# Expert inputs of a mixture layer: rows scattered by expert before, rows stored in token order and fetched by a table after

## The chip, the cores and the metric

One Trainium2 chip, one core of it. The metric is the device time of one execution in microseconds (us); shorter is better. The kernel before took 1490.29 us (median of three runs, 1489.02 to 1490.43).

## The reference, cut to what matters

A decoder trunk of two layers runs over 576 tokens (512 of a prompt, 64 of eight samples) with 1024 features, all in float32. Layer 0 mixes tokens by a gated delta rule, layer 1 by a complex state-space scan, and each is followed by a hierarchical mixture of experts:

```python
g_idx = argmax(t @ w_rg + b_rg)                      # one of 4 groups
le = (t @ w_re + b_re).reshape(-1, 4, 4)[g_idx]      # the 4 experts of that group
top_p, top_i = top_k(softmax(le), 2)                 # two experts for each token
comb = sum(one_hot(4 * g_idx + top_i) * top_p / sum(top_p) * p_group)
hid = silu(t @ w1[e]) * (t @ w3[e])                  # for each of 16 experts, 256 wide
out = sum_e (hid * comb[:, e]) @ w2[e]
```

The kernel computes only the two chosen experts of each token: 1152 pairs of token and expert in each layer.

## The kernel before, in words

The five instruction streams (PE, DVE, ACT, POOL, SP) are written out by hand with semaphores; nothing reorders them. SP issues nearly all loads and stores from one queue (q1 in the profile), POOL issues the indirect transfers and a few stores from another (q0). Weights pass through a ring of six slots of 1 MB.

A mixture layer goes as follows. The normalised tokens lie transposed in `hT`. PE computes the router's logits (L1093, L1103) and turns the tokens back into rows (L1115), which ACT copies into `htok` (part of `big`, L1469) in five tiles of 128 tokens. DVE picks the two experts of each token in a chain of some forty short steps on one tile, `extra` (L2171 to L2227). PE ranks the tokens of an expert by products with a triangle of ones (L1120, L1123). DVE turns rank and expert into a row number in a sorted array and casts it to `row_of` (L2228): 16 chunks of 128 rows, one for each expert, and up to 8 overflow chunks for experts with more than 128 tokens (`over`, `n_over`).

`scatter` (L2497) lets POOL write the rows of `htok` to these places of the array `xs` in HBM, ten indirect writes for a layer. SP waits for all ten (`scattered`, L542), loads chunks 0 and 1 into the two buffers `xc` (part of `yT`, L543), and in the loop over pairs of experts loads the next chunk as soon as a buffer has been read (`xt_full`, L553), then the next weights (L556, L558, L562), and stores the expert's output rows to `ys` (L565). PE turns a chunk (L1130), ACT copies it out (L1478, L1486), PE computes the hidden layer (L1139), ACT and DVE gate it (L1483, L2250), PE computes the outputs (L1147). In PE's stream the transposes of the next chunk stand between hidden layer and outputs of this one. For an overflow chunk SP loads three weights and then the chunk (L577, L580), and PE waits for all four. At the end POOL gathers each token's two output rows (L2524), DVE weights and adds them (L2287).

Unused rows of a chunk must not hold arbitrary bits, so the kernel fills `xs` with zeros early in layer 0 (L605, three stores of 4 MB from `S`), and the overflow part of `ys` as well (L608, two of 2 MB).

In layer 0 POOL has one more task, `turns` (L2529): a table of rotations for the scan of layer 1, built in `hT` by doubling in six rounds (L2549 to L2554, the width doubles from round to round) and then stored to HBM (L2555, 2 MB). It stands after the scatter in POOL's stream.

```python
            scatter(0)
            turns()
            gather(0)
```

Of the kernel before, what the change touches and what calls it, by code (L numbers as in the profile page):

```python
# [55 lines left out]
IDENT, TRIU, TRIU8, ONES8, MISC, SEL = 0, 1, 2, 3, 4, 5  # L56
N_CONST = 6
# [9 lines left out]
def constant_masks():  # L67
# [16 lines left out]
    misc = np.where((i >= 96) & (i < 112), j % 16 == i - 96, misc)  # L84
    sel = np.where(i < 32, (j % 32 // 8 == 1) & (i == 8 * (j // 32) + j % 8), i == 64)
    m = [i == j, i >= j, (i >= j) & same, same, misc, sel]
# [53 lines left out]
def trunk(nc, d, o, book):  # L140
    units = ring_units()
    unit_no = {u: n for n, u in enumerate(units)}
    with ExitStack() as ctx:
# [38 lines left out]
        over = ctx.enter_context(nc.sbuf_tensor("over", [P, 9], I32))  # L182
        S = sb("S", [P, H, P])
# [113 lines left out]
        s1 = [zflat[:, 2 * D + 2 * P * (2 + i):2 * D + 2 * P * (3 + i)] for i in range(2)]  # L297
        rt = extra[:, 0, :]
# [5 lines left out]
        xs_chunks, ys_chunks = (v.rearrange("(c p) n -> c p n", p=P) for v in (xs, ys))  # L304
# [19 lines left out]
        at8_stored, blocks8_in = sem("at8_stored"), sem("blocks8_in")  # L324
# [3 lines left out]
        inverse8_ready, inverse8_stored, mt8_in = sem("inverse8_ready"), sem("inverse8_stored"), sem("mt8_in")  # L328
# [7 lines left out]
        zero_ready, zeros_stored = sem("zero_ready"), sem("zeros_stored")  # L336
        one_hots_ready = sem("one_hots_ready")
        routed = sem("routed")
        overflow_known = sem("overflow_known")
        scattered = sem("scattered")  # L340
# [8 lines left out]

        over_loaded = [[sem(f"over_loaded{p}{l}") for l in range(2)] for p in range(2)]  # L350
# [100 lines left out]
        def ur(k, t, n):  # L451
# [22 lines left out]
               "row": rx[:, 681:691].rearrange("p (k t) -> p k t", k=TOP), "one": rx[:, 691:707]}  # L474
# [14 lines left out]
        def _(sp):  # L489
# [45 lines left out]
            def moe_loads(layer):  # L535
# [33 lines left out]
                def overflow_load(j, p, again=False):  # L569

                    with sp.If(n_over > j):
# [8 lines left out]
                        sp.dma_start(xc[p], xs_chunks[j + E]).then_inc(over_loaded[p][layer], 16)  # L580
# [20 lines left out]
            sp.wait_ge(zero_ready, 1)  # L601
# [1844 lines left out]
        def _(pool):  # L2446
# [49 lines left out]

            def scatter(layer):  # L2497

                pool.wait_ge(routed, layer + 1)
                if layer == 0:  # L2500
                    pool.wait_ge(zeros_stored, 80)
                for t, c0, n in tiles:
# [165 lines left out]
```

## Time and profile before

| | |
|---|---|
| median of three runs | 1490.29 us (1490.43, 1490.29, 1489.02) |
| span of the profiled execution, first to last instruction | 1490.8 us (no other time is given for this execution; 0.5 us above the median) |
| busy: PE / DVE / ACT / POOL | 87% / 43% / 24% / 10% |
| mean granted TensorE clock, as a share of 2.4 GHz | 0.918 |
| moved by DMA | 305.5 MB, 205 GB/s over the span |
| loop over experts, layer 0 and layer 1 | about 651 to 845 us and 1210 to 1404 us |
| overflow chunks (stores L2520) | none in layer 0, two in layer 1 |

The profile is one execution seen by the hardware profiler. Its page gives busy times by engine and by group of instructions; the trace behind it gives the timeline (each instruction's start and length), the chain of waits that ended last, windows (busy time in a stretch, granted clock, DMA) and the DMA transfers with their times to landing. PE has a clock that the chip grants: 1.00 stands for 2.4 GHz, 0.50 for 1.2 GHz.

### The profile page before, as it was taken

Reading aid. Unit: us, or ns where it says so; the run is one execution under the profiler, and the core shown is the slowest. Engines: PE = TensorE matmul, PEld = TensorE weight load, DVE = VectorE, ACT = ScalarE, POOL = GpSimd, SP = SyncE. Lnnn points to the kernel's source line nnn. Section 1 sums busy time; section 2 is a strip of 40 time slices with the busy share of each in tenths; the row PEclk is TensorE's granted clock in tenths of the full one; section 3 lists DMA queues with packets and bytes.
Section 4 is the critical chain, followed back from the end, with each engine's and each line's share of the span. In section 5 each row is a group of like instructions: output and inputs, shape, how many; then the busy total and the mean of one; then the engine's idle time right before and its main releaser. Section 6 shows DMA issues by size and latency. Waiting matters only on the chain. (4 is left out here: it accounts for less than half of the span.)

```text
span 1490.8 us, 22600 instructions
## 1 busy us (share of the span) xinstructions
PE 1298.3 (87%) x9262; PEld 1062.0 (71%) x9262; DVE 639.8 (43%) x1120; ACT 351.9 (24%) x451; POOL 145.7 (10%) x268
## 2 busy tenths in 40 slices
PE   5999999999998899549999669989999549999854
PEld 4787787777788777348887557887777348887734
DVE  3668777586623435601111179874111601111107
ACT  3445454343111300401111062201001501111003
POOL 0111121210000000083000110100000020000011
PEclk9899999999899899769999869969999869999986
DMA  8556656962122412569999462698312069999824
GB/s 343 222 217 275 245 205 257 367 251 59 44 45 73 156 29 65 197 231 392 359 354 357 159 254 59 118 191 242 113 57 75 12 229 341 353 360 351 301 91 149
DMA packets 113491, 305.50 MB, mean 205 GB/s; under 512 B 40512, under 2 KB 66880, under 8 KB 89600
## 3 DMA queue, kind: packets, MB, share of 16 engines
q1 hardware_dynamic: 107728, 282.31, 53.6%
q0 software_dynamic: 5680, 22.02, 4.2%
q8 instruction: 60, 0.98, 0.3%
q14 instruction: 23, 0.19, 0.0%
HBM read 241.07 MB, written 63.23 MB: 204 GB/s over the span
## 5 line engine op out<-in xcount | busy, mean ns | idle before, releaser
L834 PE MATMUL acc<-hT,ring 128*128 128x288 f32 x1280 | 322.0, 412 | 7.7 <-DVE hT L1802 7.7
L834 PEld LDWEIGHTS acc<-hT,ring 128*128 128x128 f32 x1280 | 243.6, 192 | 80.1 <-issue 15.2
L1139 PEld LDWEIGHTS acc<-zT,ring 128*128 128x128 f32 x2176 | 253.1, 195 | 20.3 <-issue 14.3
L1139 PE MATMUL acc<-zT,ring 128*128 128x128 f32 x2176 | 254.0, 279 | 4.6 <-ACT zT L1478 2.3
L1147 PE MATMUL acc<-ring,zT 128*128 128x512 f32 x272 | 124.9, 602 | 8.6 <-DVE zT L2250 2.9
L2250 DVE TENSOR_TENSOR zT<-zT,acc 128x256 f32<-128x256 f32 x32 | 13.5, 421 | 249.6 <-ACT zT L1483 249.6
L1147 PEld LDWEIGHTS acc<-ring,zT 128*128 128x128 f32 x272 | 48.9, 190 | 64.3 <-issue 62.1
L834 PE MATMUL acc<-yT,ring 128*128 128x288 f32 x384 | 93.3, 406 | 0.0
L2255 DVE COPY yT<-acc 128x1024 f32<-128x1024 f32 x32 | 39.2, 1225 | 124.8 <-PE acc L1147 124.8
L834 PEld LDWEIGHTS acc<-yT,ring 128*128 128x128 f32 x384 | 73.1, 190 | 20.0
L1483 ACT ACTIVATE zT<-acc 128x256 f32<-128x256 f32 x32 | 12.3, 384 | 316.4 <-PE acc L1139 316.4
L1130 PE MATMUL acc<-cst,yT 128*128 128x128 f32 x272 | 37.6, 284 | 52.4 <-DMA yT<-xs 52.4
L1130 PEld LDWEIGHTS acc<-cst,yT 128*128 128x128 f32 x272 | 32.5, 147 | 53.9 <-issue 50.5
L1395 PE MATMUL acc<-yT,ring 128*128 128x288 f32 x256 | 65.0, 417 | 0.3 <-issue 0.3
L1995 DVE RECIPROCAL yT<-yT 128x576 f32<-128x576 f32 x16 | 60.0, 3753 | 0.6
L1395 PEld LDWEIGHTS acc<-yT,ring 128*128 128x128 f32 x256 | 49.6, 195 | 14.6 <-issue 0.6
L1983 DVE SCALAR_TENSOR_TENSOR big<-yT,extra,big 128x512 f32<-128x512 f32 x72 | 54.1, 752 | 2.6
L2505 POOL DMA_INDIRECT xs<-big,row_of x20 | 19.1, 954 | 359.5 <-DVE row_of L2228 354.0
L2429 DVE TENSOR_TENSOR hT<-acc,extra 128x576 f32<-128x576 f32 x8 | 6.1, 758 | 110.9 <-ACT extra L1763 110.9
L876 PE MATMUL acc<-ring,zT 128*32 128x128 f32 x1536 | 49.4, 282 | 3.3 <-DMA ring<-in_w_mod_mix 3.3
L1203 PE MATMUL acc<-cst,big 128*128 128x128 f32 (+1 forms) x80 | 15.6, 362 | 37.5 <-DVE big L2287 37.5
L876 PEld LDWEIGHTS acc<-ring,zT 128*32 128x32 f32 x1536 | 41.7, 113 | 7.5 <-DMA ring<-in_w_mod_mix 3.3
(408 smaller groups left out, 1651.9 us busy)
## 6 DMA issues: line engine op xcount, KB each, us to landing
ring<-in_w SPq DMA_DIRECT2D x102, 1024.0 KB, 8.0
ring<-in_w_mod_mix SPq DMA_DIRECT2D x24, 1024.0 KB, 10.5
ring<-in_w_mod_ffn SPq DMA_DIRECT2D x24, 1024.0 KB, 8.7
yT<-xs SPq DMA_DIRECT2D x34, 512.0 KB, 8.4
ring<-in_w_in SPq DMA_DIRECT2D x16, 1024.0 KB, 12.5
ys<-yT SPq DMA_DIRECT2D x32, 512.0 KB, 8.0
xs<-S SPq DMA_DIRECT2D x3, 4096.0 KB, 34.3
ring<-in_glu SPq DMA_DIRECT2D x8, 1024.0 KB, 8.1
```

The costliest lines, as they stand in the source:

```text
L834: mm = pe.matmul(ps[:, b, 0:HT], w[:, k, :], rhs[:, k, HT * b:HT * b + HT], start=(k == 0), stop=(k == KD - 1))
L876: mm = pe.matmul(ps[B * g:B * g + B, 0, 0:P], c32[:, 4 * kh + k, :], w[:, k, P * g:P * g + P], start=(kh == 0 and k == 0), stop=(kh == 1 a ...
L1130: mm = pe.transpose(xt[:, k, :], x[:, P * k:P * (k + 1)], cst[:, IDENT, :])
L1139: mm = pe.matmul(acc[:, H_ACC, x, P * f:P * (f + 1)], wv[:, f, k, :], xt[:, k, :], start=(k == 0), stop=(k == KD - 1), skip_group_check=True)
L1147: mm = pe.matmul(y[:, b, :], hd[:, P * f:P * (f + 1)], w2[:, D * f + 512 * b:D * f + 512 * (b + 1)], start=(f == 0), stop=(f == 1))
L1203: mm = pe.transpose(out[:, k, :], otok[t % 2][0:n, P * k:P * (k + 1)], cst[0:n, IDENT, 0:n])
L1395: mm = pe.matmul(ps[:, b, 0:HT], w[:, m % 2, k, :], yT[:, k, HT * b:HT * b + HT], start=(k == 0), stop=(k == KD - 1))
L1983: step(stt(dst, raw[m % 2][:, j:j + SEQ], cw[:, m, j:j + 1], dst, ALU.mult, ALU.add))
L1995: step(dve.reciprocal(ln[(m - 3) % 2], ln[(m - 3) % 2]))
L2250: tt(hid[j], s1[j], acc[:, H_ACC, 1, 0:2 * P], ALU.mult).then_inc(hid_ready, 1)
L2255: dve.tensor_copy(yc[j], acc[:, Y_ACC + j].rearrange("p b c -> p (b c)")).then_inc(yc_ready, 1)
L2505: pool.indirect_dma_start(xs[:, :], bass.IndirectOffsetOnAxis(ap=row_of[0:n, k, t:t + 1], axis=0), htok[t][0:n, :], None).then_inc(scatter ...
```

## The change

SP stores the token rows as they are, in token order, into the first 576 rows of `xs`. DVE builds marks from the row numbers: a one-hot of 128 lanes and one of 24 chunks for each of the ten columns of `row_of`, the latter multiplied by the token number. Ten products on PE sum them to a table, 128 lanes by 24 chunks, that holds the token of each slot (0 where a slot is unused); DVE casts it to `token_of`. POOL then fetches each chunk by one indirect read of `xs` through a column of the table. In layer 0 the rounds of `turns` are divided around these reads. The zero fill of `xs` is gone, and the constants grow by one 128x128 table (64 KB).

```diff
-IDENT, TRIU, TRIU8, ONES8, MISC, SEL = 0, 1, 2, 3, 4, 5
-N_CONST = 6
+IDENT, TRIU, TRIU8, ONES8, MISC, SEL, LANE = 0, 1, 2, 3, 4, 5, 6
+N_CONST = 7
...
-                sp.wait_ge(scattered, 16 * TOP * 5 * (layer + 1))
-                for j in range(2):
-                    sp.dma_start(xc[j], xs_chunks[j]).then_inc(xc_loaded[j], 16)
+                for t, c0, n in tiles:
+                    sp.wait_ge(act_drained, at(f"read:tm{layer}_{t}"))
+                    sp.dma_start(xs[c0:c0 + n, :], htok[t][0:n, :]).then_inc(tokens_stored, 16)
...
-                            sp.wait_ge(xt_full, i * 2 + (done + j + 1))
-                            sp.dma_start(xc[j], xs_chunks[i * 2 + (2 + j)]).then_inc(xc_loaded[j], 16)
...
-                        sp.dma_start(xc[p], xs_chunks[j + E]).then_inc(over_loaded[p][layer], 16)
...
-            zero = S[:, :, :].rearrange("p h n -> p (h n)").unsqueeze(1).broadcast_to([P, CHUNKS // 3, D])
-            for c in range(3):
-                rows = xs.rearrange("(c p) n -> p c n", p=P)[:, CHUNKS // 3 * c:CHUNKS // 3 * (c + 1), :]
-                sp.dma_start(rows, zero).then_inc(zeros_stored, up(zeros_stored, by=16))
...
+                pe.wait_ge(one_hots_ready, 2 * layer + 2)
+                ps = begin(f"tk{layer}")
+                for k in range(TOP):
+                    for t, c0, n in tiles:
+                        mm = pe.matmul(ps[:, 0, 0:CHUNKS], lane_marks[0:n, 5 * k + t, :], chunk_marks[0:n, 5 * k + t, :],
+                                       start=(k == 0 and t == 0), stop=(k == TOP - 1 and t == 4))
+                mm.then_inc(acc_full, 1)
...
-                            pe.wait_ge(over_loaded[p][layer], i * 64 + 64)
+                            pe.wait_ge(over_loaded[p][layer], i * 48 + 48)
+                            pe.wait_ge(over_tokens[p][layer], i * 16 + 16)
...
-                dve.tensor_copy(row_of[:, :, :], r["row"]).then_inc(routed, 1)
-                dve.wait_ge(routed, layer + 1)
+                rows, hi, lo = (r[n].rearrange("p k t -> p (k t)") for n in ("row", "hi", "lo"))
+                step(ts(hi, rows, 1.0 / P, 0.5 / P - 0.5, ALU.mult, ALU.add))
+                step(ts(hi, hi, MAGIC, None, ALU.add))
+                step(ts(hi, hi, MAGIC, None, ALU.subtract))
+                step(stt(lo, hi, -float(P), rows, ALU.mult, ALU.add))
+                start(tt(lane_marks, bc(lo, 2, P), bc(cst[:, LANE, :], 1, 10), ALU.is_equal))
+                step(tt(chunk_marks, bc(hi, 2, CHUNKS), bc(cst[:, LANE, 0:CHUNKS], 1, 10), ALU.is_equal))
+                marks = chunk_marks.rearrange("p (k t) c -> p k t c", k=TOP)
+                tt(marks, marks, bc(bc(cst[:, MISC, 112:117], 1, TOP), 3, CHUNKS), ALU.mult).then_inc(one_hots_ready, 1)
+                dve.wait_ge(one_hots_ready, 2 * layer + 2)
+                step(dve.tensor_copy(row_of[:, :, :], r["row"]))
+                dve.wait_ge(acc_full, filled(f"tk{layer}"))
+                dve.tensor_copy(token_of[:, 0:CHUNKS], buf(f"tk{layer}")[:, 0, 0:CHUNKS]).then_inc(
+                    dve_drained, up(dve_drained, f"read:tk{layer}"))
+                dve.wait_ge(dve_drained, now(dve_drained))
...
+                            dve.tensor_copy(token_now[:, p:p + 1], token_of[:, bass.ds(i * 2 + (E + 2 + p), 1)])
                             tt(hid[p], s1[p], acc[:, H_ACC, 1, 0:2 * P], ALU.mult).then_inc(over_hid_ready[layer], 1)
...
+            def pick(tokens, p, loaded):
+
+                pool.indirect_dma_start(xc[p], None, xs[0:T, :], bass.IndirectOffsetOnAxis(ap=tokens, axis=0)).then_inc(
+                    loaded, 16)
+
+            def expert_inputs(layer, chunks):
+
+                if 0 in chunks:
+                    pool.wait_ge(dve_drained, at(f"read:tk{layer}"))
+                    pool.wait_ge(tokens_stored, 16 * 5 * (layer + 1))
+                for c in chunks:
+                    if c >= 2:
+                        pool.wait_ge(xt_full, E * layer + c - 1)
+                    pick(token_of[:, c:c + 1], c % 2, xc_loaded[c % 2] if c < E else over_tokens[c % 2][layer])
...
+            def turns(rounds):
+
+                if 0 in rounds:
+                    pool.wait_ge(act_drained, at("read:tm0_4"))
...
-            scatter(0)
-            turns()
+            turn_angles()
+            turns(range(4))
+            expert_inputs(0, range(2))
+            turns(range(4, 6))
+            expert_inputs(0, range(2, E + 2))
             gather(0)
...
-            scatter(1)
+            expert_inputs(1, range(E + 2))
             gather(1)
```

Chunks 16 and 17 (the first two overflow chunks) are fetched ahead in both layers; further ones are fetched one by one through `token_now`.

**POOL in layer 0.** `xs` is the array in HBM, `yT` holds the chunk buffers, `s5t` the angles, `hT` and `big` the table of rotations and its products. Before:

```order
L2494 COPY ring<-cst 128x1024
L2505 DMA xs<-big,row_of 3072x1024 x10
L2535 ISA
L2535 TENSOR_TENSOR s5t<-s5t 128x32
L2536 TENSOR_TENSOR s5t<-s5t 128x32
```

After:

```order
L2584 TENSOR_TENSOR big<-hT 128x128
L2588 TENSOR_TENSOR hT<-big 128x16x8
L2589 TENSOR_TENSOR hT<-big 128x16x8
L2524 DMA yT<-xs,token_of 128x1024 x2
L2584 TENSOR_TENSOR big<-hT 128x256
L2584 TENSOR_TENSOR big<-hT 128x512
L2591 DMA s_turns<-hT 128x4096
L2524 DMA yT<-xs,token_of 128x1024 x16
```

The angles and rounds 0 to 3 now stand ahead of POOL's first transfers, rounds 4 and 5 (256 and 512 wide) and the store of the table between the first two reads and the other sixteen.

**DVE behind the row numbers** (`extra` holds the router's small arrays, `zT` the marks, `acc` is PSUM). Before:

```order
L2226 TENSOR_TENSOR extra<-extra 128x80
L2227 TENSOR_REDUCE extra<-extra 128x5
L2228 CAST row_of<-extra 128x10
L2230 TENSOR_TENSOR extra<-extra,cst 128x128
L2231 TENSOR_REDUCE extra<-extra 128x8
```

After:

```order
L2238 TENSOR_REDUCE extra<-extra 128x5
L2240 TENSOR_SCALAR extra<-extra 128x10
L2241 TENSOR_SCALAR extra<-extra 128x10
L2242 TENSOR_SCALAR extra<-extra 128x10
L2243 SCALAR_TENSOR_TENSOR extra<-extra 128x10
L2244 TENSOR_TENSOR zT<-extra,cst 128x1280
L2245 TENSOR_TENSOR zT<-extra,cst 128x240
L2247 TENSOR_TENSOR zT<-zT,cst 128x240
L2249 CAST row_of<-extra 128x10
L2251 CAST token_of<-acc 128x24
```

Seven instructions come in ahead of the cast to `row_of`, and a second cast, from PSUM, behind it; between the two PE computes ten products of 128x24 (L1131 of the changed kernel).

**SP at the head of a mixture layer.** Before:

```order
L532 DMA ring<-in_w 128x2048 x6
L543 DMA yT<-xs 128x1024 x2
L583 TENSOR_LOAD over
L553 DMA yT<-xs 128x1024
L556 DMA ring<-in_w 128x2048
```

After:

```order
L539 DMA ring<-in_w 128x2048 x6
L550 DMA xs<-big 128x1024 x4
L550 DMA xs<-big 64x1024
L586 TENSOR_LOAD over
L560 DMA ring<-in_w 128x2048
```

The loads of chunks are gone from SP's queue, in front of the loop and in it, and five stores of token rows have come in.

## Rows read from the trace of the kernel before

**Rows 1.** Windows: stretch, length, busy us (instructions) of PE, PEld, DVE, ACT, POOL, clock, DMA share, GB/s.
```profile
0.00:30.00 30.00, 15.91 (x194) 12.09 (x194) 4.97 (x11) 12.81 (x22) 1.01 (x9) 0.98 0.84 326
...
275.00:300.00 25.00, 25.00 (x100) 18.50 (x99) 17.72 (x36) 9.99 (x14) 5.93 (x12) 1.00 1.02 402
```

**Rows 2.** Chain of waits, head of the mixture in layer 1: start us, length us, what.
```profile
1190.87 1.02 POOL xs L2505
...
1202.20 4.79 DMA xs<-big,row_of
...
1210.46 1.96 PE acc L1130 x8
...
1213.57 8.93 PE acc L1139 x64
```

**Rows 3.** Chain of waits, one period of the loop in layer 1.
```profile
1239.15 7.16 PE acc L1139 x64
...
1250.98 7.16 PE acc L1139 x64
```

**Rows 4.** Timeline, DVE in layer 1: start us, length us, engine, line, operation.
```profile
1189.87 0.17 DVE L2228 CAST row_of<-extra 128x10 int32<-128x10 f32 x1
...
1190.72 0.17 DVE L2232 TENSOR_SCALAR extra<-extra 128x8 f32<-128x8 f32 x1
```

**Rows 5.** Timeline, layer 0: token rows, row numbers, transposes of chunks 0 and 2.
```profile
617.29 5.24 ACT L1469 ACTIVATE big<-acc 128x1024 f32<-128x1024 f32 x5
...
630.11 0.17 DVE L2228 CAST row_of<-extra 128x10 int32<-128x10 f32 x1
...
650.88 1.94 PE L1130 MATMUL acc<-cst,yT 128*128 128x128 f32 x8 [25.00 <-DMA yT<-xs]
...
674.55 1.04 PE L1130 MATMUL acc<-cst,yT 128*128 128x128 f32 x8
```

**Rows 6.** Timeline, DVE in layer 1's mixer: two wide products.
```profile
902.16 1.22 DVE L2335 TENSOR_TENSOR big<-big 128x1024 f32<-128x1024 f32 x1
...
908.69 1.36 DVE L2347 TENSOR_TENSOR big<-big 128x1152 f32<-128x1152 f32 x1
```

**Rows 7.** Timeline, ranking products of layers 0 and 1; window behind 7.57 us of idle PE.
```profile
623.51 2.37 PE L1123 MATMUL acc<-extra,ones 128*128 128x80 f32 x10
...
1184.30 1.34 PE L1123 MATMUL acc<-extra,ones 128*128 128x80 f32 x10
...
1169.00:1172.00 3.00, 2.85 (x9) 1.43 (x11) 3.00 (x7) 2.31 (x4) 0.00 (x0) 0.50 0.00 0
```

**Rows 8.** DMA, first gather of layer 1: issues, us from issue to landing.
```profile
big<-ys,row_of POOLq DMA_INDIRECT x1, 4.6
```

**Rows 9.** POOL's timeline in layer 0, the table's landing, bytes by queue in 687 to 689 us.
```profile
647.40 0.24 POOL L2540 COPY hT<-s5t 128x32 f32<-128x32 f32 x1
...
662.33 0.61 POOL L2549 TENSOR_TENSOR big<-hT 128x256 f32<-128x256 f32 x1
...
683.98 0.63 POOL L2555 DMA_DIRECT2D s_turns<-hT  x1 [0.30 <-POOL hT L2554]
...
s_turns<-hT POOLq DMA_DIRECT2D x1, 2048.0 KB, 11.1
...
q0 software_dynamic: 47, 0.77, 89.7%
q1 hardware_dynamic: 61, 0.20, 25.2%
```

**Rows 10.** Two lines in the convolution of layer 0: ns min/median/max, first and last start.
```profile
L2468 POOL COPY extra<-yT x24: 444/715/719, 64.1 to 305.2; 128x3 f32<-128x3 f32 x24
...
L1983 DVE SCALAR_TENSOR_TENSOR big<-yT,extra,big x72: 750/752/754, 64.0 to 306.7; 128x512 f32<-128x512 f32 x72
```

**Rows 11.** DMA, layer 1's first overflow: third weight, and the chunk issued 0.43 us behind it.
```profile
ring<-in_w SPq DMA_DIRECT2D x1, 1024.0 KB, 9.6
...
yT<-xs SPq DMA_DIRECT2D x1, 512.0 KB, 10.4
```

More of the change, by code:

```diff
@@ L84, in constant_masks @@
     misc = np.where((i >= 96) & (i < 112), j % 16 == i - 96, misc)
+    misc = np.where((i >= 112) & (i < 117), P * (i - 112) + j, misc)
     sel = np.where(i < 32, (j % 32 // 8 == 1) & (i == 8 * (j // 32) + j % 8), i == 64)
-    m = [i == j, i >= j, (i >= j) & same, same, misc, sel]
+    m = [i == j, i >= j, (i >= j) & same, same, misc, sel, i]
     return np.ascontiguousarray(np.stack(m, 1).astype(np.float32))
@@ L303, in trunk @@
         xs, ys = d["xs"], d["ys"]
[L304 removed]
+        ys_chunks = ys.rearrange("(c p) n -> c p n", p=P)
         acc_full = sem("acc_full")
@@ L348, in trunk @@
         ot_full, sums_full = sem("ot_full"), sem("sums_full")
+        over_tokens = [[sem(f"over_tokens{p}{l}") for l in range(2)] for p in range(2)]
         over_loaded = [[sem(f"over_loaded{p}{l}") for l in range(2)] for p in range(2)]
@@ L1787, in seqs @@
                 return ap.rearrange("p k (b s) -> p k b s", s=LS)
+            step(dve.memset(token_of[:, :], 0))
             def norm(i, m):
@@ L2495, in _ @@
             pool.wait_ge(head_rows_ready, 1)
[L2497 to L2502, printed above, removed]
-                    pool.wait_ge(act_drained, at(f"read:tm{layer}_{t}"))
-                    for k in range(TOP):
-                        pool.indirect_dma_start(
-                            xs[:, :], bass.IndirectOffsetOnAxis(ap=row_of[0:n, k, t:t + 1], axis=0),
-                            htok[t][0:n, :], None).then_inc(scattered, 16)
+            def pick(tokens, p, loaded):
[9 more added lines that the diff above has]
+                    pick(token_of[:, c:c + 1], c % 2, xc_loaded[c % 2] if c < E else over_tokens[c % 2][layer])
             def gather(layer):
@@ L2527, in gather, with turn_angles @@
                             gathered[t], up(gathered[t], f"g{layer}_{t}", by=16))
-            def turns():
-                start = lambda ins: ins.then_inc(pool_order, up(pool_order))
-                cos_, sin_ = s5t[:, 4, :], s5t[:, 3, :]
+            start = lambda ins: ins.then_inc(pool_order, up(pool_order))
+            cos_, sin_ = s5t[:, 4, :], s5t[:, 3, :]
+            def turn_angles():
                 t0, t1, t2 = s5t[:, 5, :], s5t[:, 6, :], s5t[:, 7, :]
@@ L2539, in turns @@
                     step(tt(sin_, t2, t2, ALU.add))
-                start(pool.tensor_copy(turn_tab[0][:, :, 0], cos_))
-                step(pool.tensor_copy(turn_tab[1][:, :, 0], sin_))
-                for i in range(6):
+            def turns(rounds):
+                if 0 in rounds:
+                    pool.wait_ge(act_drained, at("read:tm0_4"))
+                    start(pool.tensor_copy(turn_tab[0][:, :, 0], cos_))
+                    step(pool.tensor_copy(turn_tab[1][:, :, 0], sin_))
+                for i in rounds:
                     n = 1 << i
```

44 lines of the change are left out of this document (26 added, 18 removed).

## The prediction

> **What bounds the kernel now.** I read the windows first. In the stretch in which the zero fill of `xs` and `ys` moves, PE is busy 25.00 of 25.00 us while DMA runs at 402 GB/s [rows 1]: those transfers delay nothing. In the loop over experts the chain of waits is PE alone: a period of two hidden layers is 11.83 us (1239.15 to 1250.98), and no DMA stands in it [rows 3]. So a chunk load in the loop is hidden with room to spare, and where it comes from, by sorted rows or by a table, is worth nothing there. The place where this change can act is the head of each mixture layer: from the cast to `row_of` to the first transposes of a chunk PE waits for a serial path. In layer 0 that is 630.11 to 650.88, 20.77 us, and PE's idle time in front of the transposes is 25.00 [rows 5]; in layer 1 it is 1189.87 to 1210.46, 20.59 us [rows 2, 4]. The chain there is ten indirect writes by POOL at 1.02 us each, the landing of the last (4.79) and the load of the chunk.
>
> **Edits with no cost.** The zero fill that goes (24 chunks, 12.6 MB) gains nothing while its cover is a full PE. Loads in the loop move from SP's queue to POOL's; POOL has nothing else there in layer 1, and SP loses a wait, so weights are issued no later. The constants grow by 64 KB: at 326 GB/s [rows 1], 0.2 us at the start.
>
> **Head of layer 1.** From 1189.87, where the cast stood:
> - Four short DVE steps at a cadence of 0.21 (0.85 from the cast to the fourth step behind it [rows 4]): 0.84. Then the marks, whose price I take from the slope between 1024 and 1152 wide, 0.14 us for 128, 1.09 ns an element [rows 6]: 1280 wide is 1.36 + 0.14 = 1.50, each of two 240 wide 1.22 − 0.85 = 0.37, rounded up to 0.4. Together 3.1.
> - Ten products on PE. The ranking in the same place shows 10 passes for its five tiles, so these are 20 passes: 2 x 2.37 = 4.7 as in layer 0, or 2 x 1.34 = 2.7 as in layer 1 [rows 7]. PE will have been idle some 7 us by then, and behind 7.57 us of idle PE the granted clock was 0.50, the 1.2 GHz level [rows 7]; I take 4.7 and keep 2.7.
> - A handover and the cast of 24 columns, 0.21 + 0.17 [rows 4]: 0.4.
> - POOL's wake: the old cast ended at 1190.04 and POOL started at 1190.87 [rows 2, 4]: 0.8.
> - The read itself, issue to landing. An indirect read of rows out of HBM is in the trace as the gather, 4.6 [rows 8]; the indirect write landed in 4.79 [rows 2]. The other end is a chunk load under full weight traffic, 10.4 [rows 11]. Traffic is quiet here (six weights were asked for long before), so 4.6.
>
> The sum is 13.7: the first transposes at 1203.6 in place of 1210.46, **−6.9** (−8.9 with a warm PE). The stores of token rows start when ACT has copied them, many us before the table, and are hidden.
>
> **Overflow chunks of layer 1.** PE waited for three weights and then a chunk that was issued 0.43 later and took 10.4, against 9.6 for the third weight [rows 11]. The first two overflow chunks are now read ahead, so the wait ends with the weight: 0.43 + 0.8 = **−1.2**, once, since both overflow loads run in one queue. Against it, two one-column copies on DVE at 0.17 to 0.21 [rows 4]: **+0.4**.
>
> **Head of layer 0.** DVE and PE need the same 3.1 + 4.7 + 0.4: the table is there at 638.3. POOL has its own work now: rounds 0 to 3 of `turns`, 647.40 to 662.33 [rows 9], 14.9 us. They may start when ACT has copied the last token rows, 617.29 + 5.24 = 622.53 [rows 5], and would end at 637.5. DVE works beside them: a POOL copy that takes 444 ns alone takes 715 beside DVE [rows 10]. I add 2 us, an estimate less than half of the full stretch of 1.6 (9 us, one end; 0 is the other). So POOL is free at about 639.5, the first read goes out at 640.0 and lands at 644.6, against 650.88: **−6.3**.
>
> Now the order of POOL decides. After the two reads (2 x 1.02 [rows 2], until 642.1) stand rounds 4 and 5, 662.33 to 683.98, 21.65 us [rows 9], then the store of 2 MB, and only then the read of chunk 2. That makes 663.8 for the store and, with its 0.63, 664.5 for the read. The transposes of chunk 2 are due 674.55 − 650.88 = 23.67 behind the first [rows 5], at 668.3. The read is in the same queue as the store, whose landing took 11.1 [rows 9]: 675.0. Behind it 0.5 MB more at the 0.77 MB in 2 us that this queue moved [rows 9] is 1.3, less if it overlaps the store's end: I take 1.0, so 676.0. PE stands still for 676.0 − 668.3 = **+7.7**. A PE that stood about this long had the lower clock [rows 7], and after such a stop eight transposes take 1.94 in place of 1.04 [rows 5] and the hidden layer 8.93 in place of 7.16 [rows 2, 3]: 0.9 + 1.8 = **+2.7**. Chunk 3 follows one period later and is then in time.
>
> The bytes by queue in 687 to 689 us bear on this step: q0 with the store took 0.77 of 0.97 MB, q1 the rest [rows 9]. The Trainium skill ("DMA: Bandwidth & Descriptors", section "Two DMAs through the same engine are not ordered") says that within one queue of one DMA engine descriptors start in order and may finish out of order; by its first half the read waits for the store, as in my sum, and no row before shows a read behind such a store.
>
> **Sum.** +0.2 − 6.9 − 1.2 + 0.4 − 6.3 + 7.7 + 2.7 = −3.4. Against the profiled span of 1490.8 that is 1487.4; the median of the runs lies 0.5 lower, so 1486.9. What a measurement of this kernel can tell from no change is 0.2%, 3.0 us; the forecast stands just beyond it.
>
> **Rivals.**
> - *The read of chunk 2 is not held by the store.* For: 16 DMA engines finish their parts at different times, and a read whose rows land early needs little of them. Against: one queue took four fifths of the bytes. Then it lands 4.6 behind 664.5, at 669.1, PE stands for 0.8 and keeps its clock: 0.2 − 6.9 − 1.2 + 0.4 − 6.3 + 0.8 = −13.0, 1477.3; with a landing of 6.6, 2 us later, 1479.3. I write 1478.
> - *The indirect reads land late, and the kernel gets slower.* Unused slots hold token 0, so 1152 pairs in 16 x 128 slots leave 56 of 128 slots of a chunk on average that all read one row of HBM; the gather, which gives the 4.6, reads distinct rows. Each us beyond 4.6 costs a us in each head (layer 0's chunk 2 is read in the same way and moves along), so −3.4 becomes +3.0 at 4.6 + 3.2 = 7.8. At the upper bound of 10.4 it is −3.4 + 11.6 = +8.2, 1498.5. For: nothing in the trace reads one row many times. Against: bytes and descriptors are those of the gather, and both indirect kinds land in 4.6 and 4.79.
> - *POOL and DVE shut each other out in layer 0.* If all of rounds 0 to 3 are stretched by 1.6, POOL is free at 646.5, the first read lands at 651.6 in place of 644.6, and as rounds 4 and 5 move along, the total is −3.4 + 7.0 = +3.6, 1493.9. Against: DVE's chain on small tiles leaves gaps. The Trainium skill ("SBUF — State Buffer", section "SBUF: two separate sides") has the shared port pair as an exclusive lock, in which whoever starts second waits; the row of POOL agrees (715 against 444), that of DVE does not (750 to 754 throughout [rows 10]). By the rule DVE's chain, too, would be late, by about as much, and the total near the same 1494.
> - *It comes out as nothing:* the store shares the engines with weights that move on, lands 3.4 later, and PE's stop is 11.1 in place of 7.7: 0.0, 1490.3. Against: while PE stands, the ring of weights is full and asks for nothing.
>
> **How the numbers follow.** The forecast has 0.55, its own range 1483 to 1491 (PE warm in the products of both layers −2 to −4; 2 us of POOL's contention either way; the stop between 6 and 10). The free read has 0.20, late reads 0.13, the shut-out 0.05, nothing 0.07. The range reaches from the free read, 1477.5, to the lower part of the late reads, 1495. Faster: 0.20 and a little over half of the forecast's 0.55, 0.51. Slower: most of the late reads, half of the shut-out and a rest of the forecast, 0.16. Same: 0.33.
>
> **What would show it.** PE should have 20 passes of 24 columns in each head, of 4.7 us in sum; POOL's first read of `xs` near 640 and 1199; first transposes near 644.6 and 1203.6; in layer 0 a stop of PE in front of chunk 2's transposes, ended by the DMA `yT<-xs`, with the table's store landing just before. A first read that lands in over 7.8, POOL free later than 646, or no stop at chunk 2 would show the forecast wrong, each in favour of one rival.

## The result and the profile after

The changed kernel took **1494.53 us** (median of 7 runs, 1491.01 to 1496.77) beside 1489.91 us of the kernel before on the same chip (7 runs, 1485.52 to 1492.04): a ratio of 1.0036, 95% interval 1.0020 to 1.0052. It is slower, where I had forecast 1486.9 and faster. The time lies in the stated range; the sign is wrong.

Set against each other stage by stage, the two profiled executions (spans 1490.8 and 1492.7 us) differ as follows. Each bound is the start of a PE instruction in the timeline.

| stage | before | after | change | forecast |
|---|---|---|---|---|
| start to router of layer 0 | 608.15 | 606.63 | −1.5 | +0.2 |
| router to first transposes, layer 0 | 42.73 | 36.52 | −6.2 | −6.3 |
| first to last transposes, layer 0 (16 chunks) | 177.62 | 191.09 | +13.5 | +10.4 |
| to the first products of layer 1's scan | 134.68 | 134.24 | −0.4 | 0 |
| the scan, to the gate's products | 63.02 | 67.58 | +4.6 | 0 |
| to the router of layer 1 | 142.95 | 144.08 | +1.1 | 0 |
| router to first transposes, layer 1 | 41.31 | 35.35 | −6.0 | −6.9 |
| 16 chunks of layer 1 | 177.70 | 177.83 | +0.1 | 0 |
| to the second overflow chunk | 36.01 | 33.68 | −2.3 | −0.8 |
| to the end | 66.63 | 65.70 | −0.9 | 0 |
| sum | 1490.80 | 1492.70 | +1.9 | −3.4 |

The table holds most of the answer: the stages that I priced came out within 1.7 us of their prices but for one, the stop in layer 0; and two stages behind it, which the change does not touch, moved by 5.7 us. It holds 1.9 of the 4.6 us by which the medians differ. A run lies some 1.7 us above its span (1494.38 for the 1492.7 of the changed kernel), so the profiled execution of the kernel before took about 1492.5, 2.6 above its median, and no trace shows in which stage.

**The stop in layer 0.** PE's timeline after the change, layer 0 (start us, length us, engine, line, operation, idle time ahead of it and what ended it):

```profile
632.32 4.83 PE L1131 MATMUL acc<-zT 128*128 128x24 f32 x20 [7.94 <-DVE zT L2247]
643.15 1.94 PE L1138 MATMUL acc<-cst,yT 128*128 128x128 f32 x8 [6.00 <-DMA yT<-xs,token_of]
646.26 10.15 PE L1147 MATMUL acc<-zT,ring 128*128 128x128 f32 x64 [1.17 <-ACT zT L1487]
656.24 1.04 PE L1138 MATMUL acc<-cst,yT 128*128 128x128 f32 x8
...
678.78 1.97 PE L1138 MATMUL acc<-cst,yT 128*128 128x128 f32 x8 [10.47 <-DMA yT<-xs,token_of]
680.55 4.69 PE L1155 MATMUL acc<-ring,zT 128*128 128x512 f32 x8
685.08 7.31 PE L1147 MATMUL acc<-zT,ring 128*128 128x128 f32 x64
692.22 1.04 PE L1138 MATMUL acc<-cst,yT 128*128 128x128 f32 x8
```

The rows that answer to [rows 5] are the second and the fifth: the first transposes come at 643.15 in place of 650.88, those of chunk 2 at 678.78 in place of 674.55, after 10.47 us in which PE waited for a read of `xs`. The transposes ran in 1.97 in place of 1.04, and the step to chunk 3 took 13.44 (678.78 to 692.22) in place of 11.90.

POOL's timeline shows when that read was sent, and the DMA views when it landed (first the issues with their us to landing, then the bytes by queue in 674 to 676 and 676 to 679 us):

```profile
638.30 1.15 POOL L2524 DMA_INDIRECT yT<-xs,token_of  x1 [0.78 <-POOL hT L2589]
...
662.32 0.61 POOL L2591 DMA_DIRECT2D s_turns<-hT  x1 [0.30 <-POOL hT L2589]
663.23 0.99 POOL L2524 DMA_INDIRECT yT<-xs,token_of  x1 [0.30 <-issue]
```

```profile
s_turns<-hT POOLq DMA_DIRECT2D x1, 2048.0 KB, 12.7
yT<-xs,token_of POOLq DMA_INDIRECT x2, 16.7
...
q1 hardware_dynamic: 71, 0.54, 66.7%
q0 software_dynamic: 70, 0.27, 33.4%
...
q1 hardware_dynamic: 112, 0.79, 65.4%
q0 software_dynamic: 113, 0.40, 34.3%
```

The store landed at 662.3 + 12.7 = 675.0, the time of the forecast to the tenth, which is luck: it went out 1.5 us earlier than in the sum (663.8) and took 1.6 us longer (12.7 against 11.1). The read of chunk 2 needed 3.8 us more, to 678.8: by then q0 held only the reads of chunks 2 and 3 and moved a third of the bytes, 0.27 of 0.81 MB and 0.40 of 1.19 MB, beside weights in q1.

**The head of layer 1**, across engines (DVE, PE, POOL, PE):

```profile
1202.12 0.17 DVE L2240 TENSOR_SCALAR extra<-extra 128x10 f32<-128x10 f32 x1
...
1202.95 1.49 DVE L2244 TENSOR_TENSOR zT<-extra,cst 128x1280 f32<-128x1280 f32 x1
...
1205.26 4.83 PE L1131 MATMUL acc<-zT 128*128 128x24 f32 x20 [7.37 <-DVE zT L2247]
...
1211.13 0.98 POOL L2524 DMA_INDIRECT yT<-xs,token_of  x1 [234.89 <-DVE token_of L2251]
...
1215.49 1.94 PE L1138 MATMUL acc<-cst,yT 128*128 128x128 f32 x8 [5.40 <-DMA yT<-xs,token_of]
```

From where the cast stood to the first transposes it is 13.4 us (1202.12 to 1215.49); the forecast was 13.7, with the marks at 1.50 (1.49), the products at 4.7 (4.83) and the landing at 4.6 (4.36 from 1211.13). Of the 20.59 of [rows 2, 4] that is a gain of 7.2; the stage in the table shows 6.0, since the ranking products, 1.34 in [rows 7], ran at the lower clock this time (2.37).

**The scan of layer 1.** Windows of the kernel before (first two rows) and after, each from some 30 us into the scan (length, busy us of PE, PEld, DVE, ACT, POOL, granted clock, DMA share, GB/s):

```profile
993.00:999.00 6.00, 6.00 (x70) 5.72 (x68) 2.40 (x7) 0.65 (x1) 0.00 (x0) 0.56 1.22 140
999.00:1005.00 6.00, 6.00 (x91) 5.78 (x90) 5.70 (x13) 0.66 (x1) 0.00 (x0) 1.00 0.74 140
```

```profile
999.00:1005.00 6.00, 6.00 (x66) 5.72 (x65) 2.40 (x7) 0.65 (x1) 0.00 (x0) 0.50 1.24 185
1005.00:1011.00 6.00, 6.00 (x46) 5.87 (x45) 4.89 (x11) 0.00 (x0) 0.00 (x0) 0.50 0.73 115
1011.00:1017.00 6.00, 6.00 (x78) 5.65 (x76) 3.19 (x7) 0.65 (x1) 0.00 (x0) 0.76 0.64 208
```

In both the clock falls to its lower level behind PE's first waits in the scan. Before, it is back at 1.00 some 35 us behind the scan's start (963.2); after, PE is busy in every one of these windows and still stands at 0.50 until some 45 us behind it (968.5). That is the 4.6 us: ten us more at half the clock are about five us of PE's work (an estimate from these windows).

### The profile page after: what moved, and what is told of

It is laid out like the page before. It is cut to its first block and busy times, and to the rows that moved or that the text cites. A ratio compares the mean times of both kernels' runs of the same rounds, so it can differ in the third digit from the quotient of the medians.

```text
span 1492.7 us, 22640 instructions
## 1 busy us (share of the span) xinstructions
PE 1313.9 (88%) x9302; PEld 1075.8 (72%) x9302; DVE 647.1 (43%) x1139; ACT 351.9 (24%) x451; POOL 167.0 (11%) x286
## 5 line engine op out<-in xcount | busy, mean ns | idle before, releaser
L2274 DVE TENSOR_TENSOR zT<-zT,acc 128x256 f32<-128x256 f32 x32 | 13.5, 421 | 221.0 <-ACT zT L1492 221.0
L2524 POOL DMA_INDIRECT yT<-xs,token_of x36 | 34.0, 946 | 562.0 <-PE acc L1138 325.1
L1212 PE MATMUL acc<-cst,big 128*128 128x128 f32 (+1 forms) x80 | 15.6, 362 | 36.2 <-DVE big L2312 36.2
```

Source lines behind the costliest of these rows:

```text
L1212: mm = pe.transpose(out[:, k, :], otok[t % 2][0:n, P * k:P * (k + 1)], cst[0:n, IDENT, 0:n])
L2524: pool.indirect_dma_start(xc[p], None, xs[0:T, :], bass.IndirectOffsetOnAxis(ap=tokens, axis=0)).then_inc(loaded, 16)
```

## Experiments

Each kernel is the changed one with the edit shown, unless said otherwise. A ratio stands against the kernel before on the same chip.

### What the stop in layer 0 is made of

**Store behind the reads.**

```diff
-                if 5 in rounds:
-                    pool.dma_start(turn_rows_, hflat[:, 0:4096]).then_inc(turns_stored, 16)
...
             turns(range(4, 6))
-            expert_inputs(0, range(2, E + 2))
+            expert_inputs(0, range(2, 4))
+            pool.dma_start(turn_rows_, hflat[:, 0:4096]).then_inc(turns_stored, 16)
+            expert_inputs(0, range(4, E + 2))
```

> Only the store of the 2 MB table moves behind the reads of chunks 2 and 3. Theory A (the read of chunk 2 waits in its queue behind the store): the read goes out at 662.3 and lands 4 to 7 us later, 666 to 669, PE's stop there falls from 10.5 to at most 1.5 us and the transposes of chunk 2 run at the higher clock; with the 10.5 us go some 2.7 us of lower clock, so 10 to 13 us in all, 1482 to 1485 where the changed kernel takes 1494.5. Theory B (indirect reads through a table land late by themselves): the read still takes over 10 us, the stop stays above 4 us and the gain is under 6 us, 1489 or more.

1483.49 us (12 runs), ratio 0.9965 (0.9938 to 0.9992): 12 us below the changed kernel on the same chip (1495.45). POOL's row of the read and PE's of chunk 2:

```profile
659.82 0.97 POOL L2524 DMA_INDIRECT yT<-xs,token_of  x1 [0.27 <-POOL hT L2589]
...
668.27 1.10 PE L1138 MATMUL acc<-cst,yT 128*128 128x128 f32 x8 [2.62 <-DMA yT<-xs,token_of]
```

The stop falls from 10.47 to 2.62 and the transposes keep the higher clock (1.10). The read lands 8.45 us after its issue, later than the 4 to 7 expected, so a stop is left: without any store ahead, a read beside weights takes about twice the 4.6 of [rows 8]. Bytes by queue from 660 to 665 us:

```profile
q1 hardware_dynamic: 269, 1.60, 97.5%
q0 software_dynamic: 1, 0.00, 0.2%
```

For some 5 us behind the read's issue q0 moved next to nothing, while q1 filled the DMA engines; in 665 to 667 the reads in q0 then took 0.62 of 0.82 MB. A share of a third is thus no fixed price of such a read.

**Half the store ahead, half behind.** Here and in the next version, too, the store is taken out of `turns`; what waits for the table counts two stores here.

```diff
+            pool.dma_start(turn_rows_[:, 0:2048], hflat[:, 0:2048]).then_inc(turns_stored, 16)
+            expert_inputs(0, range(2, 4))
+            pool.dma_start(turn_rows_[:, 2048:4096], hflat[:, 2048:4096]).then_inc(turns_stored, 16)
+            expert_inputs(0, range(4, E + 2))
```

> The table is stored in two halves, one ahead of the reads of chunks 2 and 3 and one behind them. Theory A (the reads wait in their queue behind the store): half the bytes ahead, so the read of chunk 2 lands between the 8.4 us of no store ahead and the 15.5 to 16.7 us of a whole one, 11 to 13 us behind its issue, and PE's stop is 4 to 8 us. Theory B (the queue is not what delays it, the load of the DMA engines is): both halves still run beside it, the landing stays over 14 us and the stop at 9 to 11 us.

POOL's row of the read, and PE's:

```profile
662.23 1.00 POOL L2524 DMA_INDIRECT yT<-xs,token_of  x1 [0.30 <-issue]
...
675.14 1.97 PE L1138 MATMUL acc<-cst,yT 128*128 128x128 f32 x8 [7.90 <-DMA yT<-xs,token_of]
```

12.9 us from issue to landing, between 8.45 and 15.55 (663.23 to 678.78), and a stop of 7.90. With no megabyte, one and two of the store ahead in the queue the read of chunk 2 lands after 8.5, 12.9 and 15.6 us. The delay grows with what stands ahead of it, as theory A has it. The second half went out at 664.47, so all 2 MB ran beside the reads, and a landing of over 14 us with a stop of 9 to 11, as theory B has it, did not come. (Each of the three is one profile; this version's one run took 1490.00 us.) The rule that I cited from the Trainium skill ("DMA: Bandwidth & Descriptors", section "Two DMAs through the same engine are not ordered": descriptors within one queue of one DMA engine start in order) agrees with these three numbers.

**Rounds between the reads.** Round 4 stands ahead of the read of chunk 2, the halves of round 5 ahead of those of chunks 3 and 4, the store behind that.

```diff
-            turns(range(4, 6))
-            expert_inputs(0, range(2, E + 2))
+            turns([4])
+            expert_inputs(0, [2])
+            turns([5], [0])
+            expert_inputs(0, [3])
+            turns([5], [1])
+            expert_inputs(0, [4])
+            pool.dma_start(turn_rows_, hflat[:, 0:4096]).then_inc(turns_stored, 16)
+            expert_inputs(0, range(5, E + 2))
```

> Round 4 of the rotations, the two halves of round 5 and the store stand between the reads of chunks 2, 3, 4 and 5, so that the read of chunk 2 goes out near 648.5. Theory A: no stop at chunk 2 at all, chunk by chunk 11.8 to 13 us apart, 0 to 2 us less than with the store behind (1481 to 1484). Theory B (what POOL does beside DVE delays the gating on PE's path): periods in layer 0 longer than 11.9 us while rounds 4 and 5 run, no gain over the store behind.

1477.68 us (8 runs), ratio 0.9928 (0.9898 to 0.9957). PE's row of chunk 2 has no wait, and the periods behind it are 11.91 and 11.83:

```profile
665.56 1.04 PE L1138 MATMUL acc<-cst,yT 128*128 128x128 f32 x8
```

First to last transposes take 178.92 us in place of 191.09 (181.22 with the store behind). The stop and its lower clock are thus the 12 us between the loop of the changed kernel and this one; no gating of DVE was late because of POOL. The medians of this version and the one with the store behind differ by 5.8, more than the 2.3 that the loops show and the 0 to 2 expected; the rest is not explained.

### What the lower clock costs in the heads

**Products of constants while PE waits**, on the version with rounds between the reads:

```diff
+            def filler(ps, n):
+
+                for _ in range(n):
+                    pe.matmul(ps[:, 0, 0:512], cst[:, IDENT, :], cst[:, 0:4, :].rearrange("p a n -> p (a n)"),
+                              start=True, stop=False, skip_group_check=True)
...
+                ps = begin(f"tk{layer}")
+                filler(ps, 5)
                 pe.wait_ge(one_hots_ready, 2 * layer + 2)
-                ps = begin(f"tk{layer}")
...
+                filler(acc[:, XT_ACC], 4)
                 pe.wait_ge(xc_loaded[0], 16 * (E // 2) * layer + 16)
```

> The version with rounds 4 and 5 and the store between the reads, and products of constants (128x512) on PE while it waits in the two heads: five ahead of the products of the table, four ahead of the first transposes; their result is overwritten. Theory A (the lower clock that the wait leaves behind costs 2.1 us in the table's products, 0.9 in the first transposes and 1.8 to 2.9 in the first hidden layer, in each layer): these three run at the higher clock, 4.5 to 6 us less in each head, 1466 to 1473 in place of 1477.7. Theory B (the fillers don't hold the clock, or hold PE up themselves): the table's products take over 4 us again and the gain is under 2 us.

1468.11 us (5 runs), ratio 0.9833 (0.9810 to 0.9856), the fastest version of this study and below both kernels. PE in layer 0 (first three rows) and layer 1:

```profile
630.75 2.73 PE L1138 MATMUL acc<-zT 128*128 128x24 f32 x20 [1.59 <-DVE zT L2255]
...
641.37 1.09 PE L1145 MATMUL acc<-cst,yT 128*128 128x128 f32 x8 [2.36 <-DMA yT<-xs,token_of]
643.64 9.02 PE L1154 MATMUL acc<-zT,ring 128*128 128x128 f32 x64 [1.17 <-ACT zT L1495]
...
1182.31 4.29 PE L1138 MATMUL acc<-zT 128*128 128x24 f32 x20 [2.87 <-DVE zT L2255]
...
1195.80 7.41 PE L1154 MATMUL acc<-zT,ring 128*128 128x128 f32 x64 [1.17 <-ACT zT L1495]
```

A mixed answer. The table's products fell to 2.73 in layer 0 and stayed at 4.29 in layer 1; the first hidden layer fell from 10.1 to 9.0 and from 9.0 to 7.4. By stages the heads with their first period gain 2.2 (layer 0) and 1.8 us (layer 1), not 4.5 to 6; the medians, taken on two chips, differ by 9.6, more than that explains.

### Why the scan took longer

**The same kernels again**, and plain delays ahead of the scan: the kernel before with 5.1 us, the version with the store behind with 13.1 (19 products in place of the 8 shown), the changed kernel with 5.1.

```diff
-                step(tt(yT[:, :, SEQ:T], xT[:, :, SEQ:T], bc(rb[:, SEQ:T], 1, KD), ALU.mult))
+                for _ in range(8 if i == 2 else 1):
+                    step(tt(yT[:, :, SEQ:T], xT[:, :, SEQ:T], bc(rb[:, SEQ:T], 1, KD), ALU.mult))
```

> The changed kernel once more, nothing edited. Theory A: the 5.7 us that layer 1's scan lost in the first profile (offset against the kernel before +5.3 us at its first products, +11.0 us at the router behind it) is the clock of that one execution; then this profile has a scan of another length, between the one before and the one after, and the median stays within 1491 to 1497. Theory B: the change itself makes the scan longer; then the offset at layer 1's router is +10 to +12 again. In both the stop in front of chunk 2's transposes in layer 0 is 10 to 11 us again.

> The kernel before once more, nothing edited. Theory A (the scan's clock differs from execution to execution): from the first products of the scan to layer 1's router another length than in the first profile, by 1 to 6 us. Theory B (it is fixed by the program): the same within 0.3 us.

> The kernel before with a plain delay in front of layer 1's scan: one DVE product of the norm there is repeated 7 times more, some 5.1 us, so that the scan starts where it starts in the changed kernel (near 968). Theory A (how long TensorE stays at the lower clock in the scan hangs on when the scan comes): the scan, from its first products to the gate's, takes 66 to 71 us as in the changed kernel, in place of 63 to 64, and the median is 8 to 12 us above the kernel before. Theory B (chance of each execution, or something else in the change): the scan takes 62 to 65 us again and the median rises by 4 to 6.

> The version with the store behind the reads, and 18 more of the same product (some 13.1 us), which puts its scan back to near 969. Theory A: the scan takes 66 to 71 us in place of 64.4 and the median rises by 15 to 20, to 1498 to 1504. Theory B: the scan stays at 63 to 66 us and the median rises by 12 to 14, to 1495 to 1498.

> The changed kernel and 7 more of that product, 5.1 us: the scan starts near 973.6. Theory A: the scan has another length than 67 to 70 us, shorter if what counts is the place in time; the median then rises by less than 5. Theory B: the scan is as long as chance has it, and the median rises by 5, to 1499.5 to 1501.5.

Medians: changed kernel again 1495.45 (10 runs; ratio 1.0050, 1.0022 to 1.0077); before again 1495.97 (one run); before with delay 1496.15 beside 1488.44; store behind with delay 1500.38; changed with delay 1497.26. The stop at chunk 2 was 10.35 us in the repeat. From the scan's first products to layer 1's router the kernel before took 205.97 us in its first profile and 208.05 in its second, so the program does not fix that length. The scan, from its first products to the gate's, by profile:

| kernel | scan starts | scan, us |
|---|---|---|
| before; before again | 963.2; 963.0 | 63.0; 63.8 |
| before, delay 5 | 966.5 | 58.8 |
| changed; changed again | 968.5; 968.7 | 67.6; 70.4 |
| store behind; rounds between | 955.9; 954.6 | 64.4; 63.7 |
| store behind, delay 13 | 973.4 | 71.7 |
| changed, delay 5 | 972.6 | 62.7 |
| half store | 964.2 | 68.0 |

No order by start is left: 966.5 gives the shortest, 973.4 the longest and 972.6 nearly what the kernel before has. Where a scan comes in time does not decide it; of the expected numbers those of theory A (place in time) fit two runs and miss the delayed kernel before altogether (58.8 where theory A has 66 to 71 and theory B 62 to 65). The repeat of the changed kernel missed what either theory said of it (offset at the router +14.2).

**The scan's waits filled.** Eight products of constants on PE (three ahead of the first responses, five ahead of the second), in the kernel before, in the changed one, and in the one with rounds between:

```diff
                     ps = begin(f"yg{k}")
+                    for _ in range({0: 3, 1: 5}.get(k, 0)):
+                        pe.matmul(ps[:, 0, 0:512], cst[:, IDENT, :], cst[:, 0:4, :].rearrange("p a n -> p (a n)"),
+                                  start=True, stop=False, skip_group_check=True)
```

> The kernel before with eight products of constants, 128x512, added on PE in the scan of layer 1 (three ahead of the first responses, five ahead of the second), where PE stood for 3.0 and 3.4 us; their result is overwritten. Theory A (the scan's length is a matter of TensorE's clock, which these stops take down and which comes back sooner or later by chance): the scan takes 52 to 59 us in place of 59 to 64, its granted clock is 0.9 or more, and the runs lie closer together than 10 us. Theory B (the stops do not decide the clock): the scan takes 63 us or more.

> The changed kernel with the same eight products. Theory A (the changed kernel is slower than its stages say because the clock in the scan fell out worse): with the scan's clock held, the scan is as long as in the kernel before with these products, within 1.5 us, and the median is 1 to 5 us below that kernel's, as the other stages add up to -3. Theory B (something else in the change costs the rest): the median is still 2 us or more above the kernel before with these products.

> The version with rounds 4 and 5 and the store between the reads, and the same eight products. Theory A: 10 to 15 us below the changed kernel with the products, since the stop of 10.5 us in front of chunk 2 and its lower clock are gone, so 1465 to 1475. Theory B: under 6 us below it.

Scans of 59.2, 62.7 and 61.2 us. Windows of the kernel before with the fillers, in the scan:

```profile
976.00:982.00 6.00, 6.00 (x54) 4.68 (x52) 5.70 (x13) 0.00 (x0) 0.00 (x0) 0.97 1.21 181
982.00:988.00 6.00, 6.00 (x112) 5.70 (x111) 5.70 (x13) 1.31 (x2) 0.00 (x0) 1.00 1.24 187
```

In the three profiles with fillers the clock is back, for over 10 us, 18 to 21 us behind the scan's start, and in the seventeen without them 25 to 56: what PE does in its waits has a part in it. But the scans are not shorter than the shortest without fillers (58.8 in the kernel before, 60.8 in the changed one), so the fillers' gain in clock is not shown to be a gain in time. Medians: 1490.78, 1487.34 and 1476.82, beside 1489.54 of the plain kernel before. With the fillers the changed kernel is 3.4 us below the kernel before, near what its other stages add up to; but the two ratios to the plain kernel before, 1.0018 (0.9985 to 1.0051) and 0.9993 (0.9960 to 1.0026), overlap. Theory A missed its numbers: the first scan is just above its 59, the first two differ by 3.5 and not by at most 1.5, and the runs of each spread over 14 to 21 us and not under 10. The version with rounds between came out 10.5 below the changed kernel, inside the 10 to 15 expected, though just above its 1465 to 1475. All this supports the theory in part and doesn't settle it.

**A store that lands late.** One thing in the scan did differ between the two kernels in every profile so far. SP waits for the last store of the scan's inputs, `s_u`, before it loads them in another form. SP's waits in the scan, before and after:

```profile
SPq L736 <- DMA s_u<-zT: 4.9, 1, 4.9
```

```profile
SPq L736 <- DMA s_u<-zT: 6.6, 1, 6.6
```

From the store's issue to these loads it is 5.8 to 6.0 us in the four profiles of the kernel before and its variants and 7.2 to 7.6 in those of the changed one (6.8 with the heads filled), and SP's next stores are 2.5 us later in the first two profiles (12.2 behind the store in place of 9.7). Bytes by queue in the sixth and seventh us after the issue, in the changed kernel:

```profile
q1 hardware_dynamic: 19, 0.03, 8.9%
q8 instruction: 1, 0.02, 5.8%
...
q1 hardware_dynamic: 7, 0.02, 5.7%
```

A fetch of instructions occupies one DMA engine (5.8% of 16 engines is 0.93 of one), and the last rows of the store come behind it (seven in the second window). The kernel before has the same fetch at the same place with no row behind the fetch's end. Whether this is a matter of where the instruction streams lie was tried with 40 waits that hold at once, in one stream each:

```diff
+            for _ in range(40):
+                sp.wait_ge(turns_stored, 16)
...
+            for _ in range(40):
+                pool.wait_ge(x_scaled, at(f"npre2_{KD - 1}"))
...
+            for _ in range(40):
+                dve.wait_ge(bc_compact, at("bc"))
...
+                for _ in range(40):
+                    pe.wait_ge(combined, at(f"o{layer}_0"))
```

> The changed kernel with 40 waits that hold at once in SP's stream ahead of the scan's loads. Theory A (the fetch of instructions that delays the last rows of the store of the scan's inputs is SP's own): the loads behind the store go out 5.8 to 6.1 us after its issue in place of 7.2 to 7.6. Theory B (another engine's fetch, or no matter of the stream's place): 7.2 to 7.6 again.

> The same 40 waits in POOL's stream, behind layer 0's mixture. Theory A (POOL's fetch): 5.8 to 6.1 us from the store's issue to the loads. Theory B: 7.2 to 7.6.

> The same 40 waits in DVE's stream, ahead of the scan's tables. Theory A (DVE's fetch): 5.8 to 6.1 us from the store's issue to the loads. Theory B: 7.2 to 7.6.

> The same 40 waits in PE's stream, in the idle time behind layer 0's last outputs. Theory A (PE's fetch; the version with fillers in the heads, whose PE stream is longer, is the one in which the store landed early): 5.8 to 6.1 us from the store's issue to the loads. Theory B: 7.2 to 7.6.

From the store to the loads 7.45 (SP), 7.48 (POOL), 5.98 (DVE) and 7.38 (PE); scans of 67.9, 68.1, 62.4 and 66.7; one run each, 1492.05, 1491.79, 1493.20 and 1494.68 us beside 1494.39 of the kernel before. Only DVE's shift moved the rows out from behind the fetch, and with it the scan was as short as before. So far, those with fillers left out, 4 scans with an early store took 58.8 to 63.8 (mean 62.0) and 10 with a late one 62.7 to 71.7 (mean 67.1); but 3 of the 4 are of the kernel before, so the store is not told from the rest of the change. DVE's 40 waits, however, cost 4 us on its path, so they were moved to where DVE is idle, behind layer 0's last chunk (`dve.wait_ge(overflow_known, 1)`), and the changed kernel ran beside:

> The changed kernel with 40 waits that hold at once in DVE's stream, in the idle time behind layer 0's last chunk, where DVE waits some 11 us for the gather. Theory A (the late store of the scan's inputs, 1.5 us, is what lengthens the scan to 67 us on average): the loads go out 5.8 to 6.1 us behind the store, the scan takes 59 to 64 us and the median is 3 to 7 us below the changed kernel beside it. Theory B (the scan's length is chance alone): the median is within 2 us of it though the loads go out early. If the loads go out at 7.2 to 7.6 again, the waits didn't move what they should, and this run tells neither.

> The changed kernel, nothing edited, beside the version with 40 waits. Both theories: loads 7.2 to 7.6 us behind the store, a scan of 62 to 71 us, a median of 1493 to 1497, 0.2 to 0.6% above the kernel before.

Shifted: 1492.06 us (12 runs), ratio 1.0007 (0.9989 to 1.0025). The loads went out at 7.43, so this run, by its own terms, tells neither; its scan took 68.5. Changed kernel beside it: 1491.26 us (12 runs), ratio 1.0008 (0.9981 to 1.0036), below the 1493 to 1497 that both theories had. Its scan begins and ends thus, with one window between:

```profile
968.43 1.22 PE L1259 MATMUL acc<-yT,ring 128*64 128x72 f32 x32
...
1029.24 2.26 PE L1306 MATMUL acc<-yT,ring 128*128 128x288 f32 x4 [1.11 <-ACT big L1764]
```

```profile
999.00:1005.00 6.00, 6.00 (x106) 5.70 (x105) 5.70 (x13) 0.92 (x2) 0.00 (x0) 1.00 1.25 200
```

60.8 us, with a late store (7.59), and a span of 1485.8. The clock in that window is 1.00 where the first profile of the changed kernel had 0.50. The same program from the same start (968.4 to 968.7) has thus taken 67.6, 70.4 and 60.8 us. A late store does not make a long scan by itself; that it makes one likelier is what the means say, and it is not shown.

## Why the prediction was wrong

**The step that failed in size: the read of chunk 2.** The mechanism is the forecast's: the read stands behind the table's store, and PE stops. The store landed when I said, by two errors that cancelled. For the read itself I wrote 1.3, "less if it overlaps the store's end: I take 1.0"; it took 3.8, because I priced it by what q0 moves while it holds the store (0.77 MB in 2 us, [rows 9]), and behind the store its share was a third. So the stop was 10.5 in place of 7.7. The lower clock came to 1.5 behind the stop (13.44 against 11.90) in place of 2.7: it fell on the transposes and on the outputs behind them (4.69 against 3.67), and the hidden layer, on which I had put 1.8, ran at 7.31. Another 1.3 came in the first period, which I had left out: 13.09 against 11.76, since the first hidden layer took 10.15 (four profiles of the kernel before and its variants have it at 8.8 to 10.3). Together +13.5 for +10.4. The rival "it comes out as nothing", to which I gave 0.07, had this stop (11.1) from a late store; the store was on time and the read was late.

**The step that failed in kind: the sum.** It held the stages that the change does not touch as fixed. Layer 1's scan is not: with one and the same kernel it took 60.8 to 70.4 us. In the first comparison it and the stage behind it cost the change 5.7 us, and without them the stages add up to −3.8. That this is close to the −3.4 of the sum is luck: the 3.1 us that the stop took beyond its price are made up by 1.7 at the start, 1.5 at the overflow and 1.3 in two stages priced at nothing. Three comparisons of the same two kernels gave 1.0036, 1.0050 and 1.0008, the last of them no difference, so how much slower the changed kernel is stays open as well. I had called 0.2% what a measurement can tell; a gain of 3.4 us had too little distance from it for a chance of 0.51. What the experiments did not settle is why the changed kernel's scan was long more often; the late store is the one candidate found.

**What held.** The head of layer 0 gained 6.2 (forecast 6.3), that of layer 1 took 13.4 (13.7). The chunk of the first overflow no longer ends PE's wait; a weight does, as this row shows, 1.48 against 2.58 before. That is 1.1 of the 2.3 us there; the rest is a higher clock behind the shorter wait, transposes of 1.09 in place of 1.57 and a hidden layer of 8.79 in place of 9.59, which I had not priced:

```profile
1411.48 1.09 PE L1138 MATMUL acc<-cst,yT 128*128 128x128 f32 x8 [1.48 <-DMA ring<-in_w]
```

The zero fill was worth nothing that can be seen: the router of layer 0 came at 608.2, 608.0, 604.9 and 604.0 in four profiles with it and at 603.1 to 608.0 in those without. The rival of late indirect reads fell at once: the first one of layer 0 landed in 4.7 us and that of layer 1 in 4.2, though by the count of pairs 56 of a chunk's 128 lanes on average read one row. The shut-out was small: rounds 0 to 3 took 16.4 us (621.14 to 637.52) against 14.9, +1.5 where I had taken 2. The ratio of 1.6 that I took from [rows 10] was not one of a copy alone to one beside DVE: the copy of 444 ns (67.74 us) ran beside a DVE product too (L1981, 67.65 to 68.14). One product on POOL makes up 1.25 of the 1.5, as the last section shows.

One slip did no harm to the forecast: I took the median to lie 0.5 below the profiled span. A run lies some 1.7 above its span, and it was the profiled execution that lay above the median, about 1492.5 against 1489.9.

## What to carry to other kernels

A read that an engine needs soon must not be queued behind a bulk store on the same queue: its price is the store's landing plus its own bytes at whatever share the other queues leave, and moving the store behind two reads was worth 12 us here. Work that fills one engine's wait should be cut to the spaces between the transfers that the same engine issues; with the rounds spread so the change was worth 0.7%, and 1.7% with PE kept at work in the heads (which is no merit of the change). And before a forecast of 0.2% is put on a sign, look for stages whose clock comes back late: one such stage took 60.8 to 70.4 us in one and the same program, three times that.

## What the runs showed of the hardware

- The granted clock returned at very different times in a stretch of small products in which PE was busy: some 28, 45 and 55 us behind the scan's start in three profiles of the same kernel, whose scan took 60.8, 67.6 and 70.4 us.
- POOL's products of 64 columns took some 0.3 us, but the one that started beside DVE's 1280-wide product took 1.56, and ended 0.2 behind it (POOL's rows, then DVE's):

```profile
629.72 0.31 POOL L2586 TENSOR_TENSOR big<-hT 128x64 f32<-128x64 f32 x1
629.99 1.56 POOL L2587 TENSOR_TENSOR big<-hT 128x64 f32<-128x64 f32 x1
```

```profile
629.81 1.56 DVE L2244 TENSOR_TENSOR zT<-extra,cst 128x1280 f32<-128x1280 f32 x1
```

  That agrees with the exclusive lock that the Trainium skill describes ("SBUF — State Buffer", section "SBUF: two separate sides"): the loser waits for the whole instruction. DVE's product lost next to nothing, 1.56 against 1.49 in layer 1, where POOL was idle.
- An indirect read of 128 rows of 4 KB landed in 4.2 to 5.5 us with quiet queues, 8.45 beside weights, and 15.55 behind a 2 MB store.
- A fetch of instructions took a DMA engine for 0.93 us; the store whose last rows came behind one let its loads go 7.5 us behind its issue, in place of 5.8.
